# More, and earlier, memory slots for streamed weights in an eight-core hybrid block, with re-planned engine orders

## The chip, the cores and the metric

The kernel runs on the eight cores of one Trainium2 chip. Every core computes the output of its own 64 tokens and repeats what all tokens share; there is no traffic between cores. The metric is the device time of the slowest core in microseconds. Views of the trace are of core 6, the slowest of the profiled execution.

## The reference

One layer on 512 tokens plus 16 meta tokens, width 1024, float32:

```python
u = rms_norm(h, norm_mix_pre) @ w_in          # split into sb (q,k,v), rw (r,k,v,decay,a,g), two gates
o_sb = stick_breaking_attention(sq, sk, sv)   # softplus, reversed cumulative sums, exp
o_rw = rwkv7_time_mix(*token_shift(u_rw))     # S = S*w + (S.(-kk))(kk*a) + v k ; y = S.r, per token
merged = sigmoid(gate_sb) * (o_sb @ w_branch_sb) + sigmoid(gate_rw) * (o_rw @ w_branch_rw)
h = h + rms_norm(merged @ w_out, norm_mix_post)
f = rms_norm(h, norm_ffn_pre)
f = (silu(f @ w_ffn_gate) * (f @ w_ffn_up)) @ w_ffn_down      # 2816 hidden
return h + rms_norm(f, norm_ffn_post)
```

## The kernel before

**Stages.** From 0 to about 121 us every core projects all 528 positions for keys, values and the recurrence (17 units of w_in, each split into a high and a low part, L1136). Then comes the scan, to about 285 us: nine chunks of 64 tokens, processed with small 64x64 matmuls (L1229). Then the branch projections, w_out and the feed-forward network, which need only the core's own 64 tokens.

**Own weights.** All weights that only the 64 own tokens need are streamed by SyncE in 111 units of 512 KB (16 of them 384 KB): RQ 0 to 7, XG 8, gates 9 to 24 (steps g0 to g15), branch SB 25 to 28, branch RW 29 to 32, w_out 33 to 40, feed-forward gate and up 41 to 88, down 89 to 110. A unit needs a slot of 4 KB per partition. `ring` lists the slots, `queue` hands them out in turn, and a dictionary `more` puts further slots to the front of the queue from a given unit on, as other tensors go out of use. `load_own(n)` (L493 to 506) waits until the slot is free, then issues the DMA. All of this stands on one queue, in the order of the units: a wait holds all units behind it. `own_unit` (L1199 to 1210) waits for the unit's landing and does two matmuls with it.

**Order of the scan.** Each engine follows a list of steps written out by hand (ORDER_PE, ORDER_ACT, ORDER_DVE, ORDER_POOL). A step is kind and number, then its name. i0 to i4 are inversions of a pair of chunks: A, then per level j a matmul Wj, a ScalarE copy wj, a matmul Yj, a VectorE masked copy xj and a transpose tj (m0, aab, x0 open it). s0 to s8 are the chunks: F, T0 to T2, Z1, Z, SA, S on TensorE, kh, bh, z, sa on ScalarE, aak, v, decay, s on VectorE, kp and bp on GpSimd. a0 is the attention: QM, Q01, Q23 (scores), C3 to C0 and CM (sums), O (output) on TensorE; z0 to z3, exp, ln, w on ScalarE; min, max, u0 to um, s0 to sm on VectorE. o0 to o7 (RQ, XG, TQ, TR) prepare the own tokens, with the sigmoid sg on ScalarE. g0 to g15 are gate units, b0 to b3 the SB branch units, p0 the end of the recurrence. Steps wait for each other through one counter per engine. Gate unit g0 waits for o_sb to be copied out, since it uses the same PSUM banks.

The slots that `more` adds before:

```python
more = {
    CHUNKS_AT: [(f"chunk{C0_4}", t[:, :, 0:4 * C]) for t in (at, bt, kt, vv)],
    SCORES_AT: slots_in("scores", att_at, vtok_at) + slots_in("attention", vtok_at, att_end) + slots_in("attention", zs_at, zs_end),
    LAST_FROM: [(f"chunk{C1_4}", t[:, :, 4 * C:8 * C]) for t in (at, bt, kt, vv)],
}
```

Of the kernel before, what the change touches and what calls it, by code (L numbers as in the profile page):

```python
# [139 lines left out]
s3.v a0.s0 a0.s1 i2.x2 i2.t2 a0.sm s2.decay i2.x3 i2.t3 s2.s s4.aak i2.x4 i2.t4 i2.x5 s3.decay s3.s i3.m0 i3.aab i3.x0  # L140
i3.t0 s4.v i3.x1 i3.t1 s5.aak s4.decay i3.x2 i3.t2 s4.s s5.v i3.x3 i3.t3 s6.aak i3.x4 i3.t4 s5.decay s6.v s5.s i3.x5
s7.aak i4.m0 i4.aab i4.x0 i4.t0 s6.decay i4.x1 s6.s i4.t1 s7.v i4.x2 i4.t2 s8.arb s8.aak s8.ark i4.x3 i4.t3 s8.v i4.x4
s7.decay s7.s i4.t4 p0.gain i4.x5 p0.bonus p0.shift p0.gated p0.recip p0.norm p0.out
# [1473 lines left out]
```

## Time and profile before

| | us |
|---|---|
| runs before | 374.16 and 381.41, median 377.79 |
| profiled execution, its own time | 376.12 |
| its span, slowest core | 374.3 |
| spans of the eight cores | 365.0 to 374.3 |
| TensorE matmul busy | 327.3 (87%) |
| VectorE, ScalarE, GpSimd busy | 195.2, 131.4, 58.0 |
| read from memory | 69.96 MB, 188 GB/s over the span |

In the rows below PE is TensorE's matmuls, PEld its weight loads, DVE VectorE, ACT ScalarE, POOL GpSimd, SP SyncE. "PEclk" is the granted share of TensorE's full clock, "DMA share" the mean busy share of the core's 16 DMA engines. "issue" as a releaser means that the engine waited for nothing that the profile shows.

### The profile page before, as it was taken

The page shows a single profiled execution, that of the slowest core. Times are in us where ns is not written, and L with a number is a line of the kernel's source. Part 1 is how long each engine was busy: PE and PEld are TensorE (multiplying, and loading weights), DVE is VectorE, ACT ScalarE, POOL GpSimd, SP SyncE. Part 2 cuts the span into 40 slices and gives each one's busy share as a digit, 9 for nine tenths or more (in the row PEclk, how much of TensorE's full clock was granted, in tenths as well). Part 3 has the DMA queues.
Part 4 walks back from the last instruction along what each step waited for, and adds up shares of the span by engine and source line. Part 5 has one row for each costly group of instructions (what it writes and reads, how often), then busy time and mean ns, then how long its engine had stood idle before and what let it go on. Part 6 is the DMA issues. An engine that isn't in the chain of part 4 may idle for free.

```text
span 374.3 us, 10134 instructions; the slowest of 8 cores (365.0 to 374.3 us)
## 1 busy us (share of the span) xinstructions
PE 327.3 (87%) x4546; PEld 232.8 (62%) x4546; DVE 195.2 (52%) x318; ACT 131.4 (35%) x205; POOL 58.0 (16%) x74
## 2 busy tenths in 40 slices
PE   5799999999999998977699977397797999999982
PEld 5789999999998873667557544364642453334310
DVE  1889587979788652467986735234622130011001
ACT  3845175665656240158734132124110022101021
POOL 0032415151635640002101000110000000000000
PEclk9699999999999998999899978679886999999998
DMA  6993322212232369960000799954495999999991
GB/s 166 299 287 116 114 59 76 92 59 74 97 92 78 115 169 324 341 240 5 4 2 4 206 322 334 316 182 172 136 282 152 296 318 329 306 316 330 324 402 42
DMA packets 29819, 70.88 MB, mean 189 GB/s; under 512 B 3536, under 2 KB 13904, under 8 KB 29776
## 3 DMA queue, kind: packets, MB, share of 16 engines
q1 hardware_dynamic: 29776, 70.24, 59.7%
q8 instruction: 36, 0.59, 0.7%
q14 instruction: 7, 0.06, 0.1%
HBM read 69.96 MB, written 0.26 MB: 188 GB/s over the span
## 4 chain that ended last, share of the span: by engine, by line
PE 77%; issue 8%; DMA 7%; DVE 5%; ACT 2%; SPq 0%; DVEq 0%
PE psum L1136 26%; PE psum L1207 21%; PE psum L1229 16%; DMA own_w_used<-in_w_down 5%; PE psum L1356 2%; DMA x_feat<-in_xt_in 2%; PE psum L1190 1%; DVE h_lo L857 1%; PE psum L1416 1%; PE psum L1359 1%; PE psum L1427 1%; PE psum L1214 1%; PE psum L1181 1%; PE psum L1264 1%; DVE x_sq L862 1%
## 5 line engine op out<-in xcount | busy, mean ns | idle before, releaser
L1136 PE MATMUL psum<-h_hi,w_hi 128*128 128x264 f32 x272 | 58.8, 298 | 6.0 <-DVE h_lo L857 5.3
L1136 PE MATMUL psum<-h_lo,w_hi 128*128 128x264 f32 x272 | 56.1, 288 | 0.0
L1136 PE MATMUL psum<-h_hi,w_lo 128*128 128x264 f32 x272 | 56.1, 288 | 0.0
L1136 PEld LDWEIGHTS psum<-h_hi,w_hi 128*128 128x128 f32 x272 | 43.2, 192 | 9.8 <-issue 6.3
L1136 PEld LDWEIGHTS psum<-h_lo,w_hi 128*128 128x128 f32 x272 | 43.0, 191 | 0.0
L1136 PEld LDWEIGHTS psum<-h_hi,w_lo 128*128 128x128 f32 x272 | 42.9, 192 | 0.0
L844 DVE TENSOR_TENSOR w_lo<-w_raw,w_hi 128x1024 fp32r<-128x1024 f32 x17 | 23.2, 1365 | 17.2 <-ACT w_hi L646 17.2
L724 ACT ACTIVATE w_inv<-psum 128x512 f32<-128x512 f32 (+1 forms) x25 | 13.8, 553 | 50.1 <-PE psum L1229 50.0
L646 ACT ACTIVATE w_hi<-w_raw 128x1024 fp32r<-128x1024 f32 x17 | 17.9, 1055 | 31.9 <-PE psum L1136 26.5
L1229 PE MATMUL psum<-x_inv,aab 64*64 64x64 f32 x704 | 18.5, 233 | 9.8 <-issue 7.8
L1229 PEld LDWEIGHTS psum<-x_inv,aab 64*64 64x64 f32 x704 | 14.6, 142 | 15.6 <-issue 9.0
L955 DVE COPY_PREDICATED x_inv<-byte_masks,psum 128x512 f32<-128x512 uint8 (+1 forms) x20 | 13.5, 675 | 19.7 <-PE psum L1229 19.5
L960 DVE STREAM_TRANSPOSE xt<-x_inv 64x256 f32<-64x256 f32 (+1 forms) x50 | 20.7, 413 | 0.7
L1229 PEld LDWEIGHTS psum<-w_inv,xt 64*64 64x64 f32 x576 | 11.9, 150 | 9.7 <-issue 4.0
L832 ACT ACTIVATE act_t<-psum 128x512 f32<-128x512 f32 (+1 forms) x3 | 1.7, 562 | 45.0 <-PE psum L1214 45.0
L1229 PE MATMUL psum<-w_inv,xt 64*64 64x64 f32 x576 | 14.9, 242 | 2.6 <-issue 1.8
L1207 PE MATMUL psum<-own_w_used,f_t 128*64 128x512 f32 (+1 forms) x68 | 14.2, 550 | 0.0
L902 DVE RECIPROCAL rnorm<-ksq 128x528 f32<-128x528 f32 x4 | 13.8, 3453 | 0.1
L1207 PE MATMUL psum<-own_w_used,h_own 128*64 128x512 f32 x48 | 12.9, 630 | 0.7 <-issue 0.7
L1120 DVE TENSOR_TENSOR z_tok<-psum,gain_last 128x512 f32<-128x512 f32 x1 | 0.7, 692 | 24.1 <-ACT squares L811 24.1
L1229 PE MATMUL psum<-s_st,a_t 64*64 64x64 f32 x144 | 9.4, 230 | 3.0 <-issue 2.5
L630 POOL TENSOR_TENSOR k_t<-k_t,p_chunk 128x256 f32<-128x256 f32 x8 | 5.0, 622 | 42.3 <-PE psum L1229 41.9
(303 smaller groups left out, 605.9 us busy)
## 6 DMA issues: line engine op xcount, KB each, us to landing
own_w_used<-in_w_own SPq DMA_DIRECT2D x30, 512.0 KB, 9.8
w_raw<-in_w_a SPq DMA_DIRECT2D x17, 512.0 KB, 3.5
own_w_attention<-in_w_own SPq DMA_DIRECT2D x14, 512.0 KB, 11.5
own_w_split<-in_w_own SPq DMA_DIRECT2D x13, 512.0 KB, 11.9
own_w_used<-in_w_down SPq DMA_DIRECT2D x7, 512.0 KB, 17.7
own_w_attention<-in_w_down SPq DMA_DIRECT2D x7, 512.0 KB, 13.8
own_w_used<-in_w_ffn SPq DMA_DIRECT2D x7, 384.0 KB, 9.5
x_feat<-in_xt_in SPq DMA_DIRECT2D x8, 264.0 KB, 8.7
```

The lines of the kernel that those rows point to most:

```text
L630: g.tensor_tensor(t, t, pcb, ALU.mult).then_inc(mix_pool, 1)
L646: s_.activation(w_hi[u % SPL][:], raw[u % RAW][:], ACT.Copy).then_inc(w_hi_done, 1)
L724: s_.activation(ww[:, :, 0:m, :], sides(IB, 0, m), ACT.Copy).then_inc(mix_act, 1)
L844: v_.tensor_sub(w_lo[u % SPL][:], raw[u % RAW][:], w_hi[u % SPL][:].bitcast(F32)).then_inc(w_split, 1)
L857: v_.scalar_tensor_tensor(h_lo[:, k, :], xf[:, k, :], g_k, h_hi[:, k, :].bitcast(F32), ALU.mult, ALU.subtract).then_inc(n_lo, 1)
L902: v_.reciprocal(rnorm[:], ksq[:]).then_inc(prep_dve, 1)
L955: v_.copy_predicated((x_t if j == LAST else xx)[:, :, 0:m, :], mask, sides(IB, 256, m)).then_inc(mix_dve, 1)
L960: ins = v_.transpose(side_of(x_t, head(hd), 1, m), side_of(xx, head(1 - hd), 1, m))
L1136: mm = t_.matmul(o, w[:, k * P:(k + 1) * P], xs[:, k, c0:c1], start=(k == 0 and i == 0), stop=(k == KT - 1 and i == 2))
L1207: mm = t_.matmul(psum[64 * h:64 * h + 64, b, 0:w].rearrange("p (a n) -> p a n", a=2), lhs, in_slot(n)[:, h], start=first, stop=last)
L1229: mm = t_.matmul(psum[rows(p, hd, moved), bnk + p // 2, o0:o0 + n], w(k, p), m(k, p), start=first, stop=last, skip_group_check=True)
L1356: t_.matmul(psum[64 * i:64 * i + 64, 4, :], h_own[:, n, 1 - i:OWN + 1 - i], w[:, 0:512], start=(n == 0), stop=(n == KT - 1))
```

## The change

The ring starts with 16 slots instead of 14: the memory of the gain rows and of x_own is lent to it for one use each, after which the two slots leave the queue; the four DMAs of these rows move from ahead of unit 6 to behind unit 48. The keys' memory (two slots, free after Q23) is handed out from unit 25 instead of 31. The chunk tensors are paired, at with bt and kt with vv, so that chunks 0 and 1 of a pair make one slot of eight rows of 512 bytes, free after s1.Z, and chunks 2 and 3 another, free after s3.Z; before, chunks 0 to 3 of each tensor made one slot of four rows of 1,024 bytes, free after s3.Z. The softplus and its running sums (three slots) are handed out after CM instead of O, and the buffers of the turns (u_r to q_two, with the scores four slots) after O. The feed-forward's ffn_sig and ffn_act move to memory of v_late, norm_scale, h_own and r_own. `own_unit` takes its moving operand in as many parts as the slot has. All four orders are written anew. On TensorE RQ steps are spread between i1's steps, the C steps between i2's, and the gate units start after i3.A and reach to i4.W5.

```diff
-CHUNKS_AT, SCORES_AT, LAST_FROM = 25, 31, 50
+KEYS_AT, MORE_AT, LAST_FROM, GAINS_AT = 25, 29, 50, 48
...
 ORDER_PE = order("""
-i0.A s0.F v3.V0 v2.VT i0.W1 v3.V1 i0.Y1 v3.V2 i0.W2 v3.V3 i0.Y2 s0.T0 s0.T1 s0.T2 i0.W3 v3.VT i0.Y3 s1.F s0.Z1 s0.Z
-i0.W4 o0.RQ i0.Y4 o1.RQ i0.W5 o2.RQ i0.Y5 o3.RQ i1.A o4.RQ o5.RQ o6.RQ o7.RQ o0.XG i1.W1 o0.TQ s1.T0 i1.Y1 s1.T1 s1.T2
-o0.TR i1.W2 s0.SA a0.QM i1.Y2 a0.Q01 i1.W3 s0.S s2.F i1.Y3 s1.Z1 s1.Z i1.W4 a0.Q23 i1.Y4 s2.T0 s2.T1 s2.T2 i1.W5 i1.Y5
-s1.SA i2.A s3.F i2.W1 s3.T0 s3.T1 s3.T2 i2.Y1 s1.S a0.C3 a0.C2 a0.C1 a0.C0 i2.W2 s2.Z1 s2.Z i2.Y2 a0.CM i2.W3 s2.SA
-s4.F i2.Y3 s2.S a0.O i2.W4 s3.Z1 g0.G i2.Y4 g1.G i2.W5 s3.Z s4.T0 s4.T1 i2.Y5 s3.SA g2.G s3.S i3.A g3.G g4.G g5.G
...
+i0.A s0.F v3.V0 v3.V1 i0.W1 v3.V2 i0.Y1 v3.V3 i0.W2 v2.VT i0.Y2 s0.T0 s0.T1 s0.T2 i0.W3 v3.VT i0.Y3 s1.F s0.Z1 s0.Z
+i0.W4 o0.RQ i0.Y4 o1.RQ i0.W5 o2.RQ i0.Y5 o3.RQ i1.A o4.RQ o5.RQ i1.W1 o6.RQ i1.Y1 o7.RQ i1.W2 o0.XG i1.Y2 s1.T0 o0.TQ
+o0.TR i1.W3 s0.SA s1.T1 a0.QM s1.T2 i1.Y3 a0.Q01 i1.W4 s0.S s2.F i1.Y4 s1.Z1 a0.Q23 i1.W5 s1.Z s2.T0 s2.T1 s2.T2 i1.Y5
+s1.SA i2.A s1.S i2.W1 s3.F i2.Y1 s2.Z1 s2.Z s3.T0 s3.T1 i2.W2 s3.T2 i2.Y2 s2.SA s2.S a0.C2 i2.W3 a0.C3 i2.Y3 a0.C0
+i2.W4 a0.C1 i2.Y4 s3.Z1 s4.F a0.CM i2.W5 s3.Z s4.T0 s4.T1 s4.T2 i2.Y5 s3.SA a0.O i3.A s3.S g0.G g1.G g2.G i3.W1 g3.G
...
 ORDER_ACT = order("""
...
-a0.zm s1.kh s0.sa o0.sg a0.z0 i1.w3 a0.mexp a0.z1 i1.w4 a0.mln a0.z3 a0.z2 s2.kh s2.bh i1.w5 s1.z a0.exp a0.ln i2.w1
...
+a0.zm s0.sa s1.bh s1.kh a0.z0 i1.w4 a0.z1 a0.mexp a0.mln i1.w5 a0.z3 a0.z2 s1.z s2.bh s2.kh s1.sa o0.sg a0.exp i2.w1
+a0.ln i2.w2 s3.kh s2.z s3.bh s2.sa i2.w3 i2.w4 a0.w i2.w5 s3.z s4.bh a0.wm s4.kh s3.sa a0.o i3.w1 s4.z i3.w2 s4.sa
...
 ORDER_DVE = order("""
...
-i1.t4 a0.min i1.x5 s1.decay s2.v i2.aab i2.m0 i2.x0 i2.t0 s3.aak a0.max a0.u1 a0.u0 a0.s3 a0.um a0.s2 i2.x1 i2.t1 s1.s
...
+a0.mmax i1.x5 a0.min i2.aab i2.m0 i2.x0 i2.t0 s2.v s1.decay s3.aak s1.s i2.x1 i2.t1 a0.max i2.x2 i2.t2 a0.u1 a0.s2
...
-        late_slots = (free_b - free_a) // 4096 - 2
+        late_slots = (free_b - free_a) // 4096
...
+        abkv = [nc.alloc_sbuf_tensor_at(n, [P, 2 * PAIRS, TP], F32, offset=a) for n, a in (("ab_t", at_at), ("kv_t", kt_at))]
...
-        sig_f = [sb(f"ffn_sig{i}", [P, 512]) for i in range(2)]
-        act_f = [sb(f"ffn_act{i}", [P, 512]) for i in range(2)]
+        sig_f, act_f = ([nc.alloc_sbuf_tensor_at(f"{n}{i}", [P, 512], F32, offset=a) for i, a in enumerate(at_)]
+                        for n, at_ in (("ffn_sig", (v_late_at, rs_tok_at)), ("ffn_act", (h_own_at, r_at))))
...
-            CHUNKS_AT: [(f"chunk{C0_4}", t[:, :, 0:4 * C]) for t in (at, bt, kt, vv)],
-            SCORES_AT: slots_in("scores", att_at, vtok_at) + slots_in("attention", vtok_at, att_end) + slots_in("attention", zs_at, zs_end),
+            KEYS_AT: slots_in("scores", att_at, vtok_at) + [("chunk1", t[:, :, 0:2 * C]) for t in abkv],
+            MORE_AT: slots_in("sums", zs_end, later_end) + [(f"chunk{C0_4}", t[:, :, 2 * C:4 * C]) for t in abkv]
+            + slots_in("attention", vtok_at, att_end) + slots_in("attention", turns_at, zs_end),
...
+        lent = (len(ring) - 2, len(ring) - 1)
         queue, slot_of, before, users = list(range(len(ring))), [], [], {}
         for n in range(N_OWN):
+            if n == len(ring):
+                queue = [i for i in queue if i not in lent]
...
+                elif since == "sums":
+                    sp.wait_ge(mix_pe, upto(MIX_PE, "att", 0, "CM"))
...
-            n = early_slots
-            sp.wait_ge(w_used, N_IN)
-            for dst, src in ((gain[:, 0, :], gains[0]), (gain[:, 1, :], gains[1]), (gain_last[:], gains[2]),
-                             (resid[:], x_own)):
-                sp.dma_start(dst, src).then_inc(tail_in, 16)
-            for n in range(n, N_OWN):
+            for n in range(early_slots, N_OWN):
                 load_own(n)
+                if n == GAINS_AT:
+
+                    sp.wait_ge(own_used, lent_until)
+                    for dst, src in ((gain[:, 0, :], gains[0]), (gain[:, 1, :], gains[1]), (gain_last[:], gains[2]),
+                                     (resid[:], x_own)):
+                        sp.dma_start(dst, src).then_inc(tail_in, 16)
...
-                    mm = t_.matmul(psum[64 * h:64 * h + 64, b, 0:w].rearrange("p (a n) -> p a n", a=2), lhs,
+                    mm = t_.matmul(psum[64 * h:64 * h + 64, b, 0:w].rearrange("p (a n) -> p a n", a=parts(n)), lhs,
```

## Rows read from the trace of the kernel before

**Rows 1.** The page: busy time and share of the span; the instruction queue's packets.
```profile
PE 327.3 (87%) x4546; PEld 232.8 (62%) x4546; DVE 195.2 (52%) x318; ACT 131.4 (35%) x205; POOL 58.0 (16%) x74
...
q8 instruction: 36, 0.59, 0.7%
```

**Rows 2.** Busy time by stretch: length, each engine's busy us, PEclk, DMA share, GB/s.
```profile
168.00:174.00 6.00, 5.04 (x157) 4.42 (x149) 3.69 (x10) 4.50 (x6) 1.98 (x3) 1.00 0.02 5
174.00:205.00 31.00, 25.84 (x725) 19.12 (x724) 25.83 (x49) 16.91 (x25) 3.76 (x6) 0.94 0.01 3
205.00:247.00 42.00, 30.12 (x864) 20.57 (x862) 18.20 (x36) 9.21 (x20) 2.55 (x4) 0.81 0.93 290
247.00:263.00 16.00, 13.95 (x373) 8.63 (x372) 8.32 (x22) 4.66 (x11) 1.24 (x2) 0.93 0.39 135
263.00:287.00 24.00, 18.50 (x309) 11.22 (x304) 10.35 (x31) 2.95 (x8) 0.00 (x0) 0.78 0.76 219
...
304.00:350.00 46.00, 45.98 (x235) 17.00 (x235) 5.05 (x8) 5.68 (x10) 0.00 (x0) 1.00 1.02 320
350.00:368.00 18.00, 14.82 (x67) 3.88 (x63) 0.00 (x0) 1.98 (x3) 0.00 (x0) 1.00 0.85 312
```

**Rows 3.** TensorE's waits, 168 to 205 us: releaser, total us, times, longest.
```profile
PE psum L1229 <- DVE x_inv L952: 1.5, 1, 1.5
...
PE psum L1229 <- issue: 0.9, 1, 0.9
```

**Rows 4.** TensorE's waits, 205 to 247 us.
```profile
PE psum L1229 <- issue: 11.0, 4, 4.5
```

**Rows 5.** TensorE's waits, 247 to 287 us.
```profile
PE psum L1229 <- issue: 4.3, 2, 2.5
PE psum L1207 <- issue: 1.8, 1, 1.8
```

**Rows 6.** The chain that ended last, its last DMA: start, length, what.
```profile
349.70 17.66 DMA own_w_used<-in_w_down
```

**Rows 7.** TensorE's timeline at the end: start, length, work, count, idle before.
```profile
349.46 6.18 PE L1207 MATMUL psum<-own_w_attention,act_t 128*64 128x512 f32 x28
355.55 1.08 PE L1207 MATMUL psum<-own_w_used,act_t 128*64 128x512 f32 x4
...
359.52 0.55 PE L1214 MATMUL psum<-consts,ffn_act 128*128 128x128 f32 x3
360.65 1.94 PE L1207 MATMUL psum<-own_w_split,act_t 128*64 128x512 f32 x8 [0.58 <-ACT act_t L832]
...
367.40 1.08 PE L1207 MATMUL psum<-own_w_used,act_t 128*64 128x512 f32 x4 [0.15 <-DMA own_w_used<-in_w_down]
```

**Rows 8.** Busy time by stretch of the feed-forward part, for GB/s (last column).
```profile
328.00:333.00 5.00, 5.00 (x26) 1.72 (x24) 0.40 (x1) 0.00 (x0) 0.00 (x0) 1.00 1.01 294
340.00:350.00 10.00, 10.00 (x56) 3.84 (x54) 1.24 (x2) 0.27 (x1) 0.00 (x0) 1.00 1.01 338
```

**Rows 9.** The chain of work from 172 to 206 us: Q23, two stretches of it.
```profile
172.06 1.98 PE psum L1416 x16
...
183.69 3.07 PE psum L1229 x112
186.76 1.91 PE psum L1427 x4
```

**Rows 10.** ScalarE's timeline, 162 to 166 us: the sigmoid and its table.
```profile
163.34 1.28 ACT L758 ACT_TABLE_LOAD   x1
164.64 0.26 ACT L758 ACTIVATE sig_xg<-sig_xg 128x64 f32<-128x64 f32 x1
```

**Rows 11.** VectorE's timeline, 160 to 205 us: one masked copy and transpose.
```profile
174.73 0.74 DVE L955 COPY_PREDICATED x_inv<-byte_masks,psum 128x512 f32<-128x512 uint8 x1
175.50 0.45 DVE L958 STREAM_TRANSPOSE xt<-x_inv 128x256 f32<-128x256 f32 x1
175.96 0.89 DVE L960 STREAM_TRANSPOSE xt<-x_inv 64x256 f32<-64x256 f32 x2
```

More of the change, by code:

```diff
@@ L126 @@
+i3.Y4 s6.T0 s5.SA s6.T1 s6.T2 i3.W5 g8.G i3.Y5 s5.S s7.F g9.G i4.A s6.Z1 s6.Z s7.T0 s7.T1 s7.T2 s6.SA g10.G i4.W1 s6.S
+s8.F i4.Y1 g11.G i4.W2 s7.Z1 s7.Z i4.Y2 s8.RK s8.RB s7.SA i4.W3 g12.G i4.Y3 s7.S s8.T2 g13.G g14.G i4.W4 s8.Z1 s8.Z
+i4.Y4 g15.G i4.W5 p0.UP i4.Y5 p0.BONUS s8.SA b0.SB s8.OUT1 s8.OUT b1.SB b2.SB p0.VAR b3.SB p0.SPREAD
 """)
 ORDER_ACT = order("""
-v2.vo v2.vk i0.w1 i0.w2 v3.vo s0.bh s0.kh i0.w3 v3.vk s0.z i0.w4 i0.w5 o0.uqx i1.w1 o0.xT o0.ur o0.q s1.bh o0.rT i1.w2
-a0.zm s1.kh s0.sa o0.sg a0.z0 i1.w3 a0.mexp a0.z1 i1.w4 a0.mln a0.z3 a0.z2 s2.kh s2.bh i1.w5 s1.z a0.exp a0.ln i2.w1
@@ L134 @@
+a0.ln i2.w2 s3.kh s2.z s3.bh s2.sa i2.w3 i2.w4 a0.w i2.w5 s3.z s4.bh a0.wm s4.kh s3.sa a0.o i3.w1 s4.z i3.w2 s4.sa
+s5.kh i3.w3 s5.bh s5.z i3.w4 g0.sig s5.sa i3.w5 s6.bh s6.kh s6.z s7.kh s6.sa s7.bh i4.w1 i4.w2 s7.z s7.sa i4.w3 i4.w4
+s8.z g1.sig i4.w5 p0.set s8.sa p0.square p0.root
 """)
 ORDER_DVE = order("""
-i0.m0 i0.aab i0.x0 i0.t0 s0.aak i0.x1 i0.t1 i0.x2 i0.t2 s0.v i0.x3 i0.t3 s1.aak i0.x4 i0.t4 i0.x5 i1.m0 i1.aab i1.x0
-i1.t0 o0.xd o0.x i1.x1 i1.t1 s0.decay o0.rd i1.x2 i1.t2 a0.mmin s1.v o0.r s0.s i1.x3 i1.t3 s2.aak o0.rk a0.mmax i1.x4
@@ L139 @@
-i1.t4 a0.min i1.x5 s1.decay s2.v i2.aab i2.m0 i2.x0 i2.t0 s3.aak a0.max a0.u1 a0.u0 a0.s3 a0.um a0.s2 i2.x1 i2.t1 s1.s
[L140 to L143, printed above, removed]
+i0.aab i0.m0 i0.x0 i0.t0 s0.aak i0.x1 i0.t1 i0.x2 i0.t2 s0.v i0.x3 i0.t3 s1.aak i0.x4 i0.t4 i0.x5 i1.m0 i1.aab i1.x0
@@ new lines @@
+i1.t0 i1.x1 i1.t1 i1.x2 i1.t2 s0.decay o0.rd o0.r i1.x3 i1.t3 a0.mmin s1.v o0.xd s0.s s2.aak i1.x4 i1.t4 o0.x o0.rk
+a0.mmax i1.x5 a0.min i2.aab i2.m0 i2.x0 i2.t0 s2.v s1.decay s3.aak s1.s i2.x1 i2.t1 a0.max i2.x2 i2.t2 a0.u1 a0.s2
+a0.u0 a0.um a0.s3 i2.x3 i2.t3 a0.s0 s2.decay s3.v s2.s a0.s1 i2.x4 i2.t4 s4.aak a0.sm i2.x5 s3.decay s4.v i3.m0 i3.aab
+i3.x0 i3.t0 s3.s s5.aak i3.x1 i3.t1 s4.decay i3.x2 i3.t2 s4.s s5.v i3.x3 i3.t3 s6.aak i3.x4 i3.t4 s5.decay s6.v i3.x5
+s5.s s7.aak i4.aab i4.m0 i4.x0 i4.t0 s7.v s6.decay s6.s i4.x1 i4.t1 i4.x2 s8.ark i4.t2 s8.arb s8.aak s7.decay s7.s
@@ L144 @@
+s8.v i4.x3 i4.t3 i4.x4 i4.t4 p0.gain i4.x5 p0.bonus p0.shift p0.gated p0.recip p0.norm p0.out
 """)
 ORDER_POOL = order("""
-i0.ident v2.vs i1.ident s0.kp s0.bp v3.vs i3.ident i2.ident s1.bp s1.kp o0.q2 s2.bp o0.rt s2.kp a0.mask i4.ident s3.kp
-s3.bp s4.kp s4.bp s5.kp s5.bp s6.bp s6.kp s7.bp s7.kp
+i0.ident v2.vs i1.ident s0.bp s0.kp v3.vs i3.ident i2.ident s1.kp s1.bp o0.q2 o0.rt s2.bp s2.kp a0.mask i4.ident s3.bp
+s3.kp s4.bp s4.kp s5.kp s5.bp s6.bp s6.kp s7.bp s7.kp
 """)
@@ L205, in build @@
         reset = consts[:, K_RST:K_RST + T]
+        h_own_at = cursor[0]
         h_own = sb("h_own", [P, KT, OWN + 1])
@@ L208, in build @@
         qT = sb("qT", [P, PAIRS, OWN])
+        r_at = cursor[0]
         r_t = sb("r_own", [P, PAIRS, OWN])
@@ L242, in build @@
         mix_at = cursor[0]
+        at_at = cursor[0]
         at = sb("a_t", [P, PAIRS, TP])
         bt = sb("b_t", [P, PAIRS, TP])
+        kt_at = cursor[0]
         kt = sb("k_t", [P, PAIRS, TP])
@@ L289, in build @@
         r_dif = sb("r_dif", [P, PAIRS, OWN])
+        turns_at = cursor[0]
         u_r = sb("u_r", [P, 512])
@@ L297, in build @@
         zs = sb("scores", [P, QB, 512])
+        zs_end = cursor[0]
         sp_ = sb("softplus", [P, QB, 512])
         later = [sb(f"later_sum{i}", [P, 512]) for i in range(3)]
-        zs_end = cursor[0]
+        later_end = cursor[0]
         temp_end = max(temp_end, cursor[0])
@@ L363, in in_slot, with parts @@
             if len(t.shape) == 3:
-                return t[:, :, 0:w // 2].rearrange("p (h a) n -> p h a n", h=2)
+                return t[:, :, 0:2 * w // t.shape[1]].rearrange("p (h a) n -> p h a n", h=2)
             return t[:, 0:2 * w].rearrange("p (h a n) -> p h a n", h=2, a=2)
-        cursor[0] = free_a + 4096 * late_slots
+        lent_until = max(users[i][-1] for i in lent) + 1
+        assert max(len(users[i]) for i in lent) == 1 and lent_until < W_OUT
+        def parts(n):
+            t = ring[slot_of[n]][1]
+            return t.shape[1] // 2 if len(t.shape) == 3 else 2
+        cursor[0] = free_a + 4096 * (late_slots - 2)
         gain = sb("gain_rows", [P, 2, 512])
```

13 lines of the change are left out of this document (4 added, 9 removed).

## The prediction

> **What bounds the kernel now.** I read the page's head first, then busy time by stage, then what ended TensorE's idle time, then the end of the chain. TensorE is busy 87% of the span [rows 1], so a saving must come out of its idle time, out of its clock, or out of the wait at the end. The stages tell these apart [rows 2]. From 205 to 287 us it is busy 30.1 of 42 us, 14.0 of 16 and 18.5 of 24, at a granted clock of 0.81, 0.93 and 0.78; 0.81 means that 38% of the time ran at the lower of the two levels (1.2 and 2.4 GHz). From 304 to 350 it is never idle, while DMA is full (1.02, 320 GB/s). The last 18 us hold 14.8 us of work.
>
> The idle time has three kinds. First, dependencies: from 168 to 205 us, where DMA is empty (0.02 and 0.01), TensorE is busy 5.0 + 25.8 of 37 us, 6.2 us are idle, and only 0.9 of them are "issue" [rows 2, 3]; the rest, some 5 us, waits for VectorE and ScalarE, longest for the transpose x0 (1.5 us). Second, "issue": 11.0 us in 4 pieces from 205 to 247, up to 4.5 us each, and 4.3 + 1.8 us from 247 to 287 [rows 4, 5]. These gaps lie in runs of like matmuls. TensorE's 4,546 matmuls and 4,546 weight loads against 36 instruction packets of 0.59 MB [rows 1] make 253 instructions and 16 KB a packet, so I take the gaps for code that comes late behind weight loads. This is inferred: they are there when DMA is at 0.93, not when it is empty. Per us of busy DMA that is 11.0 / (0.93 x 42) = 0.28 us, and 6.1 / (0.39 x 16 + 0.76 x 24) = 0.25 us; I use 0.27. Third, the end: the last weight unit's DMA stands in the chain for 17.66 us, and the last units wait for data [rows 6, 7].
>
> **The lookahead at the end.** Counted by the code's queue, the old ring has 31 slots and the new one 35, of which the two lent ones serve once. So the last unit, 110, went into the slot of unit 79 and now goes into that of 77: in the feed-forward part the ring reaches 33 units ahead instead of 31. A 512 KB unit takes 524 KB / 320 GB/s = 1.64 us [rows 2], so the full DMA stream that ends the kernel is 2 x 1.64 = 3.3 us shorter, if the two units were moved in an idle time of DMA before; 247 to 263 has it (0.39). TensorE can use at most this: seven units (28 records) take 6.18 us, 0.88 each [rows 7]; the nine units from 355.55 to the end at 368.48 take 7.9, the turn 0.55, the wait for its copy 0.58, in 12.93 us, so 3.9 us are waits for weights. The gain is the smaller, 3.3 us, less what the new layout costs.
>
> The paired slots (at with bt, kt with vv) take a unit in eight rows of 512 bytes a partition instead of four of 1,024. No row shows 512. From 328 to 333 us, where units of 768 and 1,024-byte rows land, DMA moved 294 GB/s, from 340 to 350, in 4 KB rows, 338 [rows 8], 13% less. Six such units in the last stream, at 0 to 26% (twice that row's loss) of 1.64 us, cost 0 to 2.6 us, less some 0.8 us for the four of 768 and 1,024 bytes that they replace. At the row's 13% it is 1.3 - 0.8 = 0.5 us, which I take. Net gain: 2.8 us, between 1.5 and 3.3. The Trainium skill ("DMA: Bandwidth & Descriptors", Specifications) puts line rate at 512 bytes and up; by that the layout is free and the sum 0.5 us lower. The trace speaks against it, as rows of 768 and 1,024 bytes already run slower.
>
> The gain rows and x_own, 1 MB or 3.3 us of DMA, move from the start of the own weights to behind unit 48. SyncE's new wait there (16 units used) was passed long before, since unit 48 itself waits for the 20th; behind it stand units 49 and up, and VectorE wants the rows only after 285 us. The DMA time is hidden in the stretch at 0.39. With that cover gone, it is 3.3 us of the last stream: the whole gain. The other addresses (ffn_sig, ffn_act, memory that is dead after the gate units and chunk 8) change no instruction: nothing.
>
> **Loads that move forward.** Before, unit 23 waits for the first gate unit, after the attention output; the DMA share from 174 to 205 is 0.01 [rows 2]. Now G14 and G15 follow RQ7 and XG, and nine units are let go in the attention stretch: two after Q23, two after s1.Z, three after CM, two after s3.Z. On SyncE's queue every one of these waits holds all that comes behind, but none of it is needed before b0, near the end of the scan. So nothing waits less for weights there: all that the nine units do is to load DMA for 9 x 1.64 = 14.8 us where it was empty, and to unload it later. The price at 0.27: 4.0 us of late code added before 205. Between 205 and the end of the scan, 28 units (34 to 61) and the gain rows (2 units' worth) replace 37 (23 to 59): 7 x 1.64 x 0.27 = 3.1 us less. Net +0.9 us, of which the 5 us of dependency idle before 205 can hide all or nothing; more hiding would be a gain, of 3.1 us at most. I take 0, since that idle is larger than what is added, and keep -3.1 to +0.9.
>
> **The new orders.** They remove and add no instruction on TensorE, VectorE or ScalarE; they can only change idle time. What differs most is Q23 to the first C: 12.7 us before (172.06 + 1.98 to 186.76) [rows 9]. Its chain is the copies of the scores, min, exp, ln, max. The new orders put more into it: the sigmoid o0.sg, whose table load takes 1.28 us and which takes 0.26 itself, ahead of exp [rows 10]; i2.w1, about 0.6 us, between exp and ln; i2.x1 and i2.t1, 0.74 and 0.45 + 0.89 us, ahead of max [rows 11]: about 4.2 us longer. In return i2.W2, i2.Y2, s2.Z1, s2.Z, s2.SA and s2.S come in front of the first C, 144 matmul records; 112 took 3.07 us [rows 9], so 3.9 us. Later the C steps are spread between W3 and Y4 and hide their copies. I take the sum as 0, the nearest value by these rows, and keep -3 (most of the dependency idle gone) to +4.2 (nothing covered). After the attention output the gate units are spread to the end of the scan, where nearly all that TensorE waits for is issue [rows 4, 5]; there is nothing to win.
>
> **The sum**, against the profiled execution's own 376.1 us (span 374.3 and 1.8 around it; the median of the two runs is 377.8, which lies between 374.2 and 381.4): 376.1 - 2.8 + 0 + 0 = 373.3 us.
>
> **Rivals.** A, faster: the code stalls of 205 to 247 go. With the burst loaded before, later loads follow the gate units, one per some 4 us, at a share like the 0.39 of 247 to 263. DMA's busy time there falls from 39 to about 22 us (16 at 0.39, and the rest of the burst), the stalls by 17 x 0.27 = 4.6 us, and of the 8 us that the lower clock costs in 42 us at 0.81 some 40% go, 3.2 us, because the clock falls behind those gaps; the added stalls before 205 hide in the dependency idle. 376.1 - 2.8 - 7.8 = 365.5. For it: no long "issue" gap where DMA is empty. Against: the units are only moved, and the price per busy us was the same in the paced stretch. B, slower: the same moved loads hit the attention stretch, where the code is dense: 157 + 725 matmuls with as many loads, 7 packets of 253. A packet of 205 to 247 cost 11.0 / 6.8 = 1.6 us. If all seven are hit and nothing comes back later, 376.1 - 2.8 + 11.3 = 384.6. It decides from where the added idle is 2.8 us over what comes back. C: the last stream is as late as before, through the 512-byte rows and the moved 1 MB: 376.1.
> The Trainium skill ("Runtime: NRT & Kernel Launch", Instruction fetch mechanics) says that the next 16 KiB block of 256 instructions comes while the present one runs and that crossing a boundary is mostly hidden. By that A and B have no price and the sum stays 373.3. The trace agrees on the size, 16 KB, and on the hiding while DMA is empty, 0.9 us in 37; it differs at a DMA share of 0.93, 11.0 us in 42.
>
> **How the numbers follow.** Forecast 0.55 (370 to 377.5, by the orders' ends in part), A 0.20, B 0.10, C 0.15. Two per cent, 368.6 and 383.6, is about what a measurement of this kernel can tell from no change. Faster by more: most of A and the orders' lower end, 0.20; slower by more: most of B and the orders' upper end with stalls, 0.09; within: 0.71. The range, 366 to 381, leaves out half of A and most of B.
>
> **What would show it.** Right: issue of unit 110 and its landing some 3 us earlier against the first feed-forward unit, and 1 us or less of waits for weights after 350; DMA at a third to a half between 174 and 205; "issue" idle there of some 4 us, and 3 us less after 205; Q23 to the first C longer than 12.7 us, with the C steps apart. Wrong: "issue" idle that falls or rises by more than 5 us in all, a clock from 205 to 247 far from 0.81, or waits for gate weights.

## The result, and the profile after

The changed kernel takes 370.47 us (median of 11 runs, 367.48 to 373.22), the kernel before 375.38 us on the same chip (10 runs, 373.77 to 382.73): a ratio of 0.9879, 95% interval 0.9849 to 0.9909, some 4.5 us faster. The ratio is taken from executions in which no group of cores ran at a lowered clock, so it is not quite the quotient of the two medians. Forecast was 373.3 us, 366 to 381. The time lies in the range and within the 2% held likeliest; but the gain did not come from where the sum put it, as the profile says at once.

The profiled execution of the changed kernel (370.47 us itself, span 368.6, slowest core 4) by stretch: length, busy time of TensorE, its weight loads, VectorE, ScalarE and GpSimd, granted clock, DMA share, GB/s. It answers to [rows 2].

```profile
168.00:174.00 6.00, 5.98 (x209) 5.54 (x211) 5.40 (x18) 3.81 (x7) 1.25 (x2) 1.00 0.01 3
174.00:205.00 31.00, 25.04 (x766) 18.43 (x758) 25.61 (x51) 19.00 (x29) 3.76 (x6) 0.94 0.24 74
205.00:247.00 42.00, 33.68 (x886) 22.93 (x886) 18.55 (x39) 8.30 (x19) 3.73 (x6) 0.84 0.73 225
247.00:263.00 16.00, 11.00 (x338) 7.17 (x329) 7.87 (x22) 3.09 (x9) 0.00 (x0) 0.91 0.87 258
263.00:287.00 24.00, 20.60 (x240) 10.65 (x237) 8.28 (x25) 4.27 (x9) 0.00 (x0) 0.85 0.64 197
304.00:350.00 46.00, 46.00 (x234) 16.96 (x234) 4.40 (x7) 4.48 (x7) 0.00 (x0) 1.00 0.98 306
350.00:363.00 13.00, 11.16 (x49) 2.64 (x43) 0.00 (x0) 2.21 (x4) 0.00 (x0) 1.00 0.81 331
```

DMA now works at 0.24 where it was empty (174 to 205), at 0.73 instead of 0.93 after that, and is full to the end as before, at 306 GB/s instead of 320. From 205 to 247 TensorE is busy 33.7 us instead of 30.1. Its waits there, and in the two stretches around it (releaser, total us, times, longest), answer to [rows 3 to 5]:

```profile
PE psum L1250 <- issue: 4.2, 2, 3.4
...
PE psum L1250 <- issue: 5.2, 3, 2.7
PE psum L1474 <- issue: 2.8, 1, 2.8
...
PE psum L1250 <- issue: 7.2, 3, 3.4
```

The first line is of 168 to 205 us, where 0.9 us stood; the next two of 205 to 247, where 11.0 stood; the last of 247 to 287, where 4.3 and 1.8 stood. The idle time of kind "issue" has moved forward, but it is not less: these lines add up to 19.4 us, those of before to 18.0 (16.3 and 15.6 us on the mean core, table below). Less are TensorE's waits for VectorE and ScalarE before 205 us, 5.1 us before and 1.7 now on these two cores. The start of the feed-forward part in TensorE's timeline of the kernel before:

```profile
304.53 1.94 PE L1207 MATMUL psum<-own_w_split,f_t 128*64 128x512 f32 x8
```

And of the changed kernel:

```profile
300.62 1.94 PE L1228 MATMUL psum<-own_w_used,f_t 128*64 128x512 f32 x8
```

It comes 3.9 us earlier on the slowest core. From there to the last weight matmul it was 367.40 - 304.53 = 62.9 us [rows 7] and is 361.64 - 300.62 = 61.0 us, by the timeline at the end and the last DMA of the chain, which answer to [rows 6, 7]:

```profile
349.84 3.73 PE L1228 MATMUL psum<-own_w_attention,act_t 128*64 128x512 f32 x16
353.77 1.08 PE L1228 MATMUL psum<-own_w_attention,act_t 128*64 128x512 f32 x4 [0.20 <-DMA own_w_attention<-in_w_down]
354.79 0.55 PE L1235 MATMUL psum<-consts,ffn_act 128*128 128x128 f32 x3
355.91 1.08 PE L1228 MATMUL psum<-own_w_attention,act_t 128*64 128x512 f32 x4 [0.58 <-ACT act_t L853]
356.82 4.18 PE L1228 MATMUL psum<-own_w_used,act_t 128*64 128x512 f32 x16
361.64 1.08 PE L1228 MATMUL psum<-own_w_used,act_t 128*64 128x512 f32 x4 [0.64 <-DMA own_w_used<-in_w_down]
...
349.20 12.40 DMA own_w_used<-in_w_down
```

So the scan gave 3.9 us and the end 1.9, where the sum had 0 and 2.8. The last line is from the chain: the last unit's DMA stands in it for 12.40 us instead of 17.66.

One core is a thin basis here: in one execution of this kernel the first feed-forward unit starts between 286.8 us (core 2) and 300.6 us (core 4). The table under the next heading therefore gives means of eight cores, from the same views of every core. Such a mean is good to some 2 us (in the table the changed kernel and its repeat e12 differ by 1.4 us in F0, e3 and its repeat e11 by 1.7); the ratios carry the verdicts.

### The profile page after: what moved, and what is told of

Same layout as the page of the kernel before. It is cut to its first block, busy times and chain, and to the rows that moved or that the text cites. A ratio compares the mean times of both kernels' runs of the same rounds, so it can differ in the third digit from the quotient of the medians.

```text
span 368.6 us, 10134 instructions; the slowest of 8 cores (356.5 to 368.6 us)
## 1 busy us (share of the span) xinstructions
PE 324.9 (88%) x4546; PEld 231.2 (63%) x4546; DVE 194.6 (53%) x318; ACT 129.6 (35%) x204; POOL 56.9 (15%) x74
## 2 busy tenths in 40 slices
DMA packets 35963, 70.88 MB, mean 192 GB/s; under 512 B 3536, under 2 KB 20048, under 8 KB 35920
## 4 chain that ended last, share of the span: by engine, by line
PE 80%; issue 8%; DMA 5%; DVE 3%; ACT 2%; POOL 0%; SPq 0%; DVEq 0%; POOLq 0%; ACTq 0%
PE psum L1157 26%; PE psum L1228 22%; PE psum L1250 17%; DMA own_w_used<-in_w_down 3%; PE psum L1377 2%; DMA w_raw<-in_w_a 2%; PE psum L1211 1%; DVE h_lo L878 1%; PE psum L1448 1%; PE psum L1474 1%; PE psum L1437 1%; PE psum L1380 1%; PE psum L1202 1%; PE psum L1235 1%; PE psum L1285 1%
## 5 line engine op out<-in xcount | busy, mean ns | idle before, releaser
L976 DVE COPY_PREDICATED x_inv<-byte_masks,psum 128x512 f32<-128x512 uint8 (+1 forms) x20 | 13.5, 675 | 28.4 <-PE psum L1250 28.3
L1250 PE MATMUL psum<-x_inv,aab 64*64 64x64 f32 x704 | 17.6, 233 | 2.4 <-issue 2.3
L1250 PEld LDWEIGHTS psum<-w_inv,xt 64*64 64x64 f32 x576 | 11.5, 143 | 12.0 <-issue 5.6
L1228 PE MATMUL psum<-own_w_used,h_own 128*64 128x512 f32 x48 | 14.2, 693 | 0.2 <-issue 0.2
L1250 PE MATMUL psum<-sa_st,bh 64*64 64x64 f32 x128 | 6.4, 255 | 7.4 <-issue 6.9
L651 POOL TENSOR_TENSOR b_t<-b_t,p_chunk 128x256 f32<-128x256 f32 x8 | 5.0, 623 | 47.2 <-PE psum L1250 47.0
```

What stands on the lines that cost most here:

```text
L651: g.tensor_tensor(t, t, pcb, ALU.mult).then_inc(mix_pool, 1)
L976: v_.copy_predicated((x_t if j == LAST else xx)[:, :, 0:m, :], mask, sides(IB, 256, m)).then_inc(mix_dve, 1)
L1228: mm = t_.matmul(psum[64 * h:64 * h + 64, b, 0:w].rearrange("p (a n) -> p a n", a=parts(n)), lhs, in_slot(n)[:, h], start=first, stop=last)
L1250: mm = t_.matmul(psum[rows(p, hd, moved), bnk + p // 2, o0:o0 + n], w(k, p), m(k, p), start=first, stop=last, skip_group_check=True)
```

## The experiments

First theory (O): the new orders shorten the scan, the slots give little. Its rival (S): the slots and the earlier loads give the gain. Beside both stands the disputed price of the prediction, "issue" idle as code that comes late behind weight loads. F0 is the start of the first feed-forward matmul, "end part" the time from F0 to the end of the last weight matmul, "issue" TensorE's idle time of that kind before and after 205 us, "DMA" the busy time of the DMA engines from 168 to 287 us (share times length, added over three stretches), GB/s the pace from 305 to 350. All but the ratio are means of the eight cores of a profiled execution.

```
kernel             ratio to before [95%]       F0    end part  issue 168-205  205-287  DMA   GB/s
before             1                          297.7   65.4        0.3         16.0     66.3  318
changed kernel     0.9879 [0.9849, 0.9909]    292.5   64.5        3.7         11.9     73.9  310
e1_orders          0.9963 [0.9932, 0.9994]    293.1   68.5        0.4         13.2     68.2  318
e2_slots           0.9898 [0.9849, 0.9947]    294.7   63.9        2.3         13.6     72.1  311
e3_rows            0.9856 [0.9803, 0.9910]    293.4   62.9        2.9         12.5     72.5  316
e6_late            0.9988 [0.9958, 1.0019]    296.5   65.0        0.4         14.8     71.0  310
e8_pairs           0.9966 [0.9943, 0.9989]    294.3   65.1        2.4         12.9     72.8  312
e9_rows_old        0.9913 [0.9881, 0.9944]    296.7   63.3        1.3         14.0     68.7  316
e4_half_mid        (359.4 us, 1 run)          281.3   65.5        2.6          4.8     60.0  270
e5_half_tail       0.9806 [0.9753, 0.9860]    293.1   60.1        4.2         11.7     69.2  150
e10_depth3         0.9744 [0.9707, 0.9781]    290.1   63.7        2.6         10.9     77.3  313
e11_rows_again     0.9823 [0.9787, 0.9859]    295.1   63.2        2.8         12.8     71.6  315
e12_change_again   0.9899 [0.9865, 0.9933]    293.9   64.4        3.8         12.3     72.4  309
e13_depth2         1.0045 [1.0018, 1.0073]    287.3   78.4        2.7          8.9     66.4  314
```

**Orders alone, slots alone.** e1 puts the four new order tables into the kernel before, e2 the four old ones into the changed kernel.

> The four new orders on the old memory, slots and loads: the queue of the old ring, its four-row layout, the gain rows at their old place. Theory O (the orders give the gain): the scan keeps its 4 to 5 us, fewer waits for VectorE and ScalarE between 168 and 205 and gate units that free slots later, so that DMA's share and the issue idle of 205 to 247 fall; time about 371.5, ratio 0.985 to 0.992 to the kernel before. Rival S (the slots and the earlier loads give it): the time stays that of the kernel before, ratio 0.997 to 1.003, with 11 us of issue idle between 205 and 247 as before.

> The new slots, layout, loads and place of the gain rows under the four old orders. Theory O: only the end is earlier, by 0.9 us as the mean core of the changed kernel shows, and nine units loaded ahead only move code stalls; ratio 0.995 to 1.000. Rival S: ratio 0.985 to 0.992 as with the whole change. A third way: the burst hits the dense stretch of the old orders and it is slower, 1.002 to 1.01.

Neither way of e1 came true. The orders alone do bring F0 forward, by 4.6 us as theory O says, and the slowest core of e1 shows it (first row: 294.49 where 304.53 stood). But the end part is 3.1 us longer, so the gain shrinks to 0.4%. Its TensorE timeline shows where it goes; the second row is one of thirteen such waits for weights from 339 us on, the last row holds the last weight matmuls:

```profile
294.49 3.65 PE L1207 MATMUL psum<-own_w_split,f_t 128*64 128x512 f32 x16
...
350.35 1.08 PE L1207 MATMUL psum<-own_w_attention,act_t 128*64 128x512 f32 x4 [0.84 <-DMA own_w_attention<-in_w_down]
...
362.99 2.30 PE L1207 MATMUL psum<-own_w_used,act_t 128*64 128x512 f32 x8 [0.91 <-DMA own_w_used<-in_w_down]
```

e2 gives 1.0%, most of the whole change's 1.2%: rival S. Theory O falls as the main cause. A scan that is shorter, with DMA no further along, only waits longer at the end.

**The early loads.** In the changed kernel the two slots of the scores wait for Q23; in e6 for the attention output, and on SyncE's in-order queue the seven units behind them wait as well.

```
                 elif since == "scores":
-                    sp.wait_ge(mix_pe, upto(MIX_PE, "att", 0, "Q23"))
+                    sp.wait_ge(mix_pe, upto(MIX_PE, "att", 0, "O"))
```

> The changed kernel with its two slots of the scores let go only after the attention output; all units behind them on SyncE's queue wait with them, so the nine units load after about 210 us as they did before. If late code follows the load of DMA: the issue idle of 168 to 205 falls from 3 to 4 us to under 1, and that after 205 grows by 3 to 4 us; time within 1.5 us of the changed kernel. If the early loads are what makes the scan shorter: 3 us or more slower than the changed kernel, ratio over 0.996. If issue idle has nothing to do with DMA: the 3 to 4 us before 205 stay.

With the early loads gone, all of the gain is gone: 0.9988 against 0.9879 and 0.9899 for the changed kernel, 0.9 to 1.1% or 3.4 to 4.1 us. On the mean core F0 comes 4.0 us later in e6, and the end part is no shorter for it. The rows of the paired slots, which the next experiments price, are still in e6. Both of e6's first two ways held in part: the idle time of kind "issue" moved back, from 3.7 to 0.4 us before 205 and from 11.9 to 14.8 us after it, and it cost more than the 1.5 us that was allowed for a mere move. The slowest core of e6 by stretch, and its waits from 205 to 247:

```profile
168.00:205.00 37.00, 32.30 (x962) 25.32 (x961) 31.10 (x67) 22.62 (x34) 5.00 (x8) 0.91 0.01 3
205.00:247.00 42.00, 30.13 (x821) 19.30 (x810) 17.88 (x36) 8.34 (x18) 3.72 (x6) 0.92 0.84 260
...
PE psum L1250 <- issue: 11.2, 5, 4.2
```

DMA is empty again before 205, and 11.2 us of "issue" stand where the kernel before had 11.0. Before 205 the early loads' gaps are cheap, because they fall into time in which TensorE waits for VectorE and ScalarE anyway: those waits are 4.2 us in e6 and 2.0 in the changed kernel, so that the whole idle time there is 4.6 against 5.7 us. After 205 the same loads cost 2.9 us more.

**The rows of the paired slots.** e3 takes the chunk slots back to four rows of 1,024 bytes, all after chunk 3 (as many slots, two units later); e8 has e3's times with the change's 512-byte rows; e9 is e3 under the old orders.

```
-KEYS_AT, MORE_AT, LAST_FROM, GAINS_AT = 25, 29, 50, 48
+KEYS_AT, MORE_AT, LAST_FROM, GAINS_AT = 25, 27, 50, 48
-            KEYS_AT: slots_in("scores", att_at, vtok_at) + [("chunk1", t[:, :, 0:2 * C]) for t in abkv],
+            KEYS_AT: slots_in("scores", att_at, vtok_at),
e3:  MORE_AT: ... [(f"chunk{C0_4}", t[:, :, 0:4 * C]) for t in (at, bt, kt, vv)]
e8:  MORE_AT: ... [(f"chunk{C0_4}", t[:, :, i:i + 2 * C]) for i in (0, 2 * C) for t in abkv]
```

> The changed kernel with the chunk slots in the old form: four slots of 1,024-byte rows after chunk 3 instead of two pairs of 512-byte rows after chunks 1 and 3; as many slots, two units loaded later. If the 512-byte rows are what cost the end its gain: 1 to 2.5 us faster than the changed kernel, ratio 0.982 to 0.985 to the kernel before, and F0 to the last unit shorter by as much. If the last stream is full anyway and its pace does not depend on the rows: within 0.5 us of the changed kernel, ratio 0.9865 to 0.9895.

> The kernel of e3 (all chunk slots let go after chunk 3), but with the paired form of the change: eight 512-byte rows a partition instead of four of 1,024. Against e3 it differs in the rows alone, against the changed kernel in when two units are let go alone. Theory L (the rows cost the end 2.5% of DMA's pace, 310 against 316 to 318 GB/s on the mean core from 305 to 350 us, some 1.5 us): ratio 0.988 to 0.992 to the kernel before and 310 GB/s there. Rival E (the rows cost nothing, and letting two units go early is what cost): ratio 0.984 to 0.987 as e3, and 316 GB/s.

> The slots of e3 under the four old orders. If slots and orders add up on the slowest core (e1 gave 0.4%, e2 1.0%): 0.4% slower than e3, ratio 0.989 to 0.991. If the orders' gain counts only as far as DMA is ahead at the end, and e3's lighter rows give it that: 0.986 or less here too, by 1.5 us below e2.

> The kernel of e3 once more, beside the changed kernel on the same chip (next run): e3 and e8 differ in the rows of the paired slots alone and came out at 0.9856 and 0.9966 on two chips. Theory L (lighter rows are worth some 1.5 us at the end): 0.985 to 0.988, and 0.3 to 0.6% under the next run. Rival: the two came out apart by chance, and this run is within 0.2% of the next.

> The changed kernel itself, on the same chip as e10 and e11. Theory L: 0.988 to 0.991. Rival: as e11 within 0.2%.

e3 (0.9856) came out between its two ways, e8 (0.9966) past both of its own, and e11 (0.9823) below its range. The three runs e3, e9 and e11 with 1,024-byte rows moved 315 to 316 GB/s from 305 to 350 us, the kernel before and e1 318 (e10 and e13, of the same form, 313 and 314); the five with 512-byte rows whose weights are whole (changed kernel, e12, e2, e6, e8) 309 to 312. The slowest core of e11 in this stretch:

```profile
305.00:350.00 45.00, 45.00 (x228) 16.32 (x226) 4.24 (x6) 4.17 (x6) 0.00 (x0) 1.00 1.01 314
```

The slowest core of e12, on the same chip:

```profile
305.00:350.00 45.00, 45.00 (x230) 16.23 (x226) 4.24 (x6) 3.00 (x6) 0.00 (x0) 1.00 1.00 309
```

The end part is 62.9 to 63.3 us in e3, e9 and e11 and 63.9 to 65.1 with the pairs. Side by side on one chip e11 beats e12 by 369.80 against 372.67 us, 2.9 us or 0.8%, and this although it lets two units go later. Theory L holds in sign, and the loss is larger than the 1.5 us expected. On the mean core of all their runs the two are only 0.7 us apart, so most of the 2.9 us lies in the slowest core. e8 against e3, the purer pair, gives 1.1%, but on two chips. The other difference, letting two units go early, is a gain and not the cost that rival E made it: e8, which lets them go late, is slower than the changed kernel with the same rows (0.9966 against 0.9879 and 0.9899, each against the kernel before on its own chip). The pairs thus buy a gain of earlier loads with a larger cost of the rows. e9 (0.9913, just past the upper end of what was expected) against e3 and e11 says that the orders are worth 0.6 to 0.9% here; e2 against the changed kernel said 0 to 0.2%, e1 0.4%. So the orders are worth something between nothing and 0.9%.

**Half the bytes.** In e4 units 23 to 57, in e5 units 58 to 110 load half of their bytes, and both matmuls read that half.

```
+                if 23 <= n <= 57:      # e5: 58 <= n <= 110
+                    sp.dma_start(in_slot(n)[:, 0], src[:, 0]).then_inc(own_in[slot_of[n]], 16)
...
-                                   in_slot(n)[:, h], start=first, stop=last)
+                                   in_slot(n)[:, 0 if 23 <= n <= 57 else h], start=first, stop=last)
```

> The changed kernel, but units 23 to 57 load only the first half of their bytes and both matmuls of such a unit read that half: half of these weights' columns is left out of the computation, no instruction is. Theory: issue idle is code that comes late behind weight loads; with half the load, the issue idle from 168 to 287 us of the mean core (3.7 + 8.1 + 3.9 = 15.7 us) falls to 6 to 10 us, and the first feed-forward unit comes 5 to 8 us earlier. Rival: issue idle has nothing to do with DMA: it stays at 14 us or more, and the time changes at the end alone.

> The changed kernel, but units 58 to 110 load only the first half of their bytes and both matmuls of such a unit read that half: half of these weights' columns is left out of the computation, no instruction is. It shows TensorE's own time for the end. If the weights at the end still cost what is left of the 3.9 us: first feed-forward unit to last matmul 61 to 62 us on every core instead of 62 to 67, time 1 to 3 us shorter. If the end were bound by DMA by much more: 5 us or more.

e4 settles the price: with half the load the "issue" idle from 168 to 287 falls from 15.6 to 7.4 us, and F0 comes 11 us earlier, more than expected, because the granted clock comes back too: 0.95 on the mean core from 205 to 247, where the changed kernel has 0.88. Its slowest core has this stretch and these waits in it:

```profile
205.00:247.00 42.00, 38.59 (x1136) 25.81 (x1136) 23.92 (x54) 11.39 (x27) 3.72 (x6) 0.92 0.47 143
...
PE psum L1478 <- issue: 2.5, 1, 2.5
PE psum L1254 <- issue: 0.5, 1, 0.5
```

That these gaps follow the weight loads is now shown. That the late thing is code, which the prediction inferred from the packet count [rows 1], the traces show too, since they hold the time of every instruction packet. Of the gaps of kind "issue" over 1 us that begin between 168 and 287 us, on all eight cores, 48 of 49 in the kernel before and 46 of 46 in the changed one end 0.9 to 1.8 us after a 16 KB packet of the instruction queue has landed, in all fourteen traces 609 of 611; of moments picked at random in this stretch only 15% do. In the longest gap of [rows 4], from 239.3 to 243.8 us, the packet lands at 242.3. A packet moves in 1.1 us on the mean in the kernel before, in the changed one and in e4, so it is late because it starts late. Most packets are in time even here: some 19 land on a core in this stretch, and some six such gaps stand in it.

e5 gives TensorE's own time for the end part: 60.1 us on every core (61 to 62 were expected), so that on the mean core 65.4 - 60.1 = 5.3 us of the kernel before and 4.4 us of the changed one were waits for weights. On the slowest cores it is less: 63.9 (to the end of the last matmul) - 60.1 = 3.8 us before, which is the 3.9 us of the prediction, and the whole time fell by 0.7 to 0.9% at most (0.9806 against 0.9879 and 0.9899).

**How much is under way.** The trace of e3 showed units of the burst after the attention output landing 10 to 12 us after their issue, up to nine of them under way. e10 adds one wait to e3, e13 the same with two in place of three:

```
+                if 25 <= n <= 60:
+                    sp.wait_ge(*own_landed(n - 3))      # e13: n - 2
```

> The kernel of e3 with one wait more on SyncE's queue: units 25 to 60 are issued only once the unit three before has landed, so that at most three are under way (in e3 up to nine, 10 to 12.6 us from issue to landing). If code waits behind the data that is queued ahead of it: landing within some 5 us of issue, and the 14 to 16 us of issue idle from 168 to 287 us fall to 6 to 10 us, the first feed-forward unit 4 us or more earlier, ratio 0.970 to 0.983 to the kernel before. If code shares DMA's pace with whatever is under way, however much is queued: issue idle as in e3 within 1.5 us, ratio 0.984 to 0.988. If three are too few to keep DMA full: its share from 205 to 287 falls, the end is later, ratio over 0.99.

> As e10, but at most two units under way among units 25 to 60. e10 cut the issue idle of 205 to 247 us from 9.3 to 7.5 us (mean core, against e11) and put the first feed-forward unit 5 us earlier. If what is queued ahead of the code is its price: 5.5 to 6.5 us there, first feed-forward unit another 1 to 3 us earlier; if DMA stays as full as in e10, ratio 0.965 to 0.973. If two do not keep DMA full (a unit takes some 2 us before its first byte): its share from 205 to 287 us falls by 0.05 or more, the end waits longer for weights, ratio 0.975 to 0.985. If e10's gain came by chance: ratio near 0.983 and 9 us of issue idle.

e10 is the fastest kernel of the study: 366.20 us against 376.02 for the kernel before and 369.80 for e11 on the same chip, ratio 0.9744 [0.9707, 0.9781]. The DMA issues from 200 to 245 us (count, KB each, median us from issue to landing), slowest core of e11:

```profile
own_w_attention<-in_w_own SPq DMA_DIRECT2D x6, 512.0 KB, 8.6
own_w_used<-in_w_own SPq DMA_DIRECT2D x5, 512.0 KB, 13.2
```

The same two groups of e10:

```profile
own_w_attention<-in_w_own SPq DMA_DIRECT2D x6, 512.0 KB, 5.2
own_w_used<-in_w_own SPq DMA_DIRECT2D x5, 512.0 KB, 6.3
```

TensorE's waits from 205 to 247 us on the slowest core of e11:

```profile
PE psum L1250 <- issue: 5.9, 3, 2.4
PE psum L1474 <- issue: 3.6, 1, 3.6
PE psum L1228 <- issue: 0.6, 1, 0.6
```

The same of e10, and its busy time by stretch:

```profile
PE psum L1252 <- issue: 5.1, 5, 1.9
PE psum L1476 <- issue: 3.0, 1, 3.0
...
205.00:247.00 42.00, 34.42 (x932) 22.84 (x935) 19.30 (x41) 9.33 (x21) 3.74 (x6) 0.88 0.77 253
247.00:287.00 40.00, 34.21 (x556) 18.59 (x548) 15.52 (x43) 6.62 (x15) 0.00 (x0) 0.91 0.93 270
```

DMA was not less busy for it, the gaps became shorter and fewer (over 1 us from 205 to 247: 3.4 a core of 2.5 us in e11, 2.8 of 1.8 us in e10). On the mean core "issue" from 205 to 247 fell from 9.3 us at 32.2 us of DMA (0.29 per us) to 7.5 at 33.3 (0.23), and from 168 to 287 from 15.6 to 13.5; the granted clock from 205 to 247 rose from 0.86 to 0.91. The 13.5 us are above the 6 to 10 us that pure waiting behind the queue was to leave. The 2.1 us less of it and the clock, 0.05 higher over 42 us, 2.1 us by estimate, make most of the 5.0 us at F0. So the amount queued is a part of the price, not all of it.

e13 shows the other side of the trade. F0 is again 2.8 us earlier and "issue" again less (6.7 us from 205 to 247, 0.22 per us of DMA), but two units do not keep DMA full. Its slowest core, and one of its waits at the end:

```profile
205.00:247.00 42.00, 35.29 (x1092) 23.20 (x1092) 21.88 (x48) 10.42 (x24) 3.72 (x6) 0.96 0.73 220
247.00:287.00 40.00, 37.29 (x446) 19.63 (x438) 16.15 (x42) 7.75 (x18) 0.00 (x0) 1.00 0.69 209
...
367.01 1.08 PE L1230 MATMUL psum<-own_w_used,act_t 128*64 128x512 f32 x4 [0.90 <-DMA own_w_used<-in_w_down]
```

The DMA share falls to 0.73 and 0.69 although the clock is the highest of all kernels with whole weights (0.92 and 0.98 on the mean core), and the end part grows to 78.4 us. At 1.0045 e13 is slower than the kernel before, past all of its ways.

**What the table says as a whole.** Add the DMA time from 168 to 287 us to the end of the last weight matmul (F0 plus end part). The twelve kernels with whole weights give 428.7 to 432.5 us, though the two terms themselves range over 11 and 12 us: 66.3 + 363.1 for the kernel before, 73.9 + 357.0 for the changed one, 77.3 + 353.8 for e10, 66.4 + 365.7 for e13. Below 430 are only kernels with 1,024-byte rows, with 512-byte rows all are above 430.5. From 287 to 350 us the DMA share is 0.97 or more in all of them, so that a us of transfer done before counts about once, whatever TensorE does in between. This holds as long as weights are late at the end: the end part can't fall below e5's 60.1 us, and e10's is 3.6 us above it.

F0 in turn is idle time and clock. On the mean core TensorE's idle time from 168 to 287 us is 23.0 us in the kernel before, 18.9 in the changed one, 17.5 in e10 and 11.7 in e4. The share of the clock that was not granted, times the length, an estimate of what the lower clock costs, is 12.0, 9.6, 9.1 and 5.3 us. F0 less these two is 262 to 265 us in all fourteen kernels, though F0 itself goes from 281 to 298. Of the changed kernel's earlier F0 some 4.1 us are thus less idle time and 2.4 us a better clock, less 1.3 us that this account leaves open.

## Why the prediction was right or wrong

**Sign and range** held, and the inference that the "issue" gaps are late code held too. The sum, -2.8 us, was 1.7 us short of the measured -4.5, and its parts were sized wrongly in three places. That it came so near is in part luck: the one term that it counts as a gain gave a third of its size on the mean core, and two terms put at 0 gave the rest.

**The lookahead at the end: mis-sized.** The term was -2.8 us; the end part became 0.9 us shorter on the mean core, 1.9 on the slowest. The wanted waits were there (3.8 us by e5, as worked out). What ate the gain is the 512-byte rows: 0.5 us in the sum, but a pace of 310 instead of 318 GB/s over the whole last stream, 2.5% of some 70 us or 1.8 us, and 2.9 us of the slowest core's time in e12 against e11. With 1,024-byte rows the end part is 2.2 to 2.5 us shorter than before (e11, e3). The rule of the Trainium skill ("DMA: Bandwidth & Descriptors", Specifications) that puts line rate at 512 bytes and up was weighed against the trace, and the trace was right: rows of 512 and of 1,024 bytes do not run alike here (309 to 312 against 313 to 318 GB/s). Unit 110's stand in the chain fell, and the waits for weights after 350 us came to 0.8 us on the slowest core, as was to be seen on a right forecast; but its landing against F0 was only some 2 us earlier, not 3.

**Loads that move forward: the value taken, 0, was wrong.** The prices were near. Against e6, which lacks the early loads alone, the changed kernel has 3.3 us of "issue" more before 205 where 4.0 were forecast, and 2.9 us less after it where 3.1 were forecast. The error is in the choice between the bounds of -3.1 and +0.9: by e6 the early loads are worth 3.4 to 4.1 us, past the lower bound. The added gaps fall into waits that are there anyway, the clock costs some 1.7 us less than in e6 (an estimate as above), for which the sum had no term, and the transfers done early keep the earlier F0 from coming back as waits at the end. DMA's share from 174 to 205 was 0.24, not a third to a half, as all that stands behind the wait for CM was let go only near 202 us. This is a part of rival A, at its smaller end: the gaps from 205 to 247 did fall, from 11.5 to 8.1 us, but the clock there hardly came back (0.86 to 0.88 on the mean core); it did behind it, from 0.92 to 0.96 between 247 and 287 us (0.95 by the orders alone, e1). In e4 and e10, where the gaps of 205 to 247 are shorter, the clock there is 0.95 and 0.91.

**The new orders: 0 taken, some 1.4 us measured** (e1: 0.9963, between 0.2 and 2.5 us). Q23 to the first C is 4.5 us longer on the slowest core, where 4.2 were worked out, and 4.0 us longer in e1 on the mean core, where no loads fall into it:

```profile
170.99 1.98 PE psum L1437 x16
...
177.54 3.43 issue
...
190.19 1.05 PE psum L1448 x2
```

172.98 to 190.19 is 17.2 us instead of 12.7 [rows 9], and it costs nothing: TensorE's idle time from 168 to 205 us is 4.7 us in e1 and 5.3 in the kernel before, as other matmuls fill the stretch and the C steps are spread. But "there is nothing to win" after the attention output was wrong: in e1, where the gate units are spread to the end of the scan, the loads go more evenly (DMA busy 35.9 us from 205 to 247 instead of 38.5, and 31.8 instead of 27.0 after it), and "issue" after 205 fell by 2.8 us. Moving the sigmoid alone back ahead of the attention was not tried.

**The gain rows** at their new place were hidden, as forecast, as far as the changed kernel's trace shows: VectorE's waits there name ScalarE and TensorE. Their move was not tried by itself.

**The premise behind it all** was that the scan and the last stream are two terms that add. They do not: e1 took 4.6 us off the scan and kept 1.4. Rows of the kernel before showed it already, DMA full from 304 us to the end [rows 2] behind a stretch at 0.01.

**Rivals.** B (the moved loads hit the dense stretch and nothing comes back) and C (last stream as late as before) fell. e6, which has C's 512-byte rows and moved 1 MB and lacks the early loads, lies at 0.9988, about where C had put the changed kernel. The rule of the Trainium skill that A and B were weighed against ("Runtime: NRT & Kernel Launch", Instruction fetch mechanics: crossing into the next block of instructions is mostly hidden) would have left e4's and e10's "issue" idle as it was; it moved by 8.2 and 2.1 us. The traces agree with it where DMA is empty: from 168 to 205 us seven packets land on a core of the kernel before and no gap over 1 us stands there. They differ where DMA is at 0.9: from 205 to 247 us six packets land and four such gaps stand there.

## What to carry to other kernels

Where DMA is full from some point to the end, count how many us of transfer are done before that point: a load moved into empty time counts in full, and compute saved without it comes back for the most part as waits at the end (3.1 of 4.6 us in e1). Keep few loads under way at a time, as what is queued delays whatever else needs the DMA engines, but measure the limit from both sides: here three units took 0.8% off the time (e10 against e11) and two added 2.2% (e13). A slot whose layout cuts the rows of a transfer costs pace on every later use.

## What the runs showed of the hardware that was not expected

- How much is queued matters, not only how busy DMA is: with up to nine 512 KB units under way "issue" idle was 0.29 us per us of busy DMA, with three 0.23, with two 0.22, and landing took 13.2, 6.3 and 4.1 us for the same group of loads on the slowest cores.
- Nearly every pause of TensorE over 1 us in the scan that the profile calls "issue" was late code: from 168 to 287 us 609 of 611 ended 0.9 to 1.8 us after a 16 KB instruction packet had landed. The packet itself moved in 1.1 us; it was its start that came late.
- Three units under way (1.5 MB) kept DMA at 0.77 and 0.93 of its time from 205 to 247 and from 247 to 287 us on the slowest core, two (1 MB) at 0.73 and 0.69 (0.79 and 0.93, 0.73 and 0.76 on the mean core).
- The form of the rows shows on the page as well, 35,963 packets instead of 29,819 for the same 70.88 MB:

```profile
DMA packets 35963, 70.88 MB, mean 192 GB/s; under 512 B 3536, under 2 KB 20048, under 8 KB 35920
```
